# Two plain pairs instead of three ahead of the seven-product pairs in a feed-forward map, and the last activation sums signalled one by one

**Trace summary.** The page is one execution under the profiler, slowest core; times in us unless marked ns, Lnnn a source line. Parts: engine busy times, 40 slices in busy tenths (PEclk is TensorE's granted clock), DMA queues, the critical chain, the costliest instruction groups (busy, mean ns, idle before and its releaser), DMA issues.

```text
span 2778.4 us, 41312 instructions
## 1 busy us (share of the span) xinstructions
PE 2749.3 (99%) x16146; PEld 2327.7 (84%) x16146; DVE 1280.8 (46%) x2468; ACT 720.0 (26%) x1518; POOL 862.8 (31%) x697
## 2 busy tenths in 40 slices
PE   8999999999999999999999999999999999999998
PEld 6888877777777778787777799999899999998886
DVE  6431355536555644454444432343375555543224
ACT  5111122225555532222111221011232222221011
POOL 2433422202211222221122233535023444455240
PEclk9999999999999999999999999999999999999999
DMA  4323356553333234456555454243122222245221
GB/s 149 119 92 133 106 197 205 201 168 123 97 121 126 82 126 165 156 186 193 183 168 180 154 196 139 103 148 137 66 89 70 71 79 86 71 148 173 84 60 64
DMA packets 277776, 362.11 MB, mean 130 GB/s; under 512 B 28514, under 2 KB 172514, under 8 KB 277602
## 3 DMA queue, kind: packets, MB, share of 16 engines
q1 hardware_dynamic: 277602, 359.74, 39.0%
HBM read 257.24 MB, written 111.35 MB: 133 GB/s over the span
## 4 chain that ended last, share of the span: by engine, by line
PE 95%; DVE 2%; ACT 1%; issue 1%; DMA 1%; SPq 0%; ACTq 0%; DVEq 0%
PE psum L530 22%; PE psum L1318 14%; PE psum L2677 14%; PE psum L2046 13%; PE psum L555 10%; PE psum L1011 3%; PE psum L1037 2%; PE psum L2659 2%; PE psum L2079 2%; PE psum L2092 2%; PE psum L1999 1%; PE psum L2701 1%; PE psum L1432 1%; PE psum L1027 1%; PE psum L2085 1%; PE psum L989 1%
## 5 line engine op out<-in xcount | busy, mean ns | idle before, releaser
L356 POOL TENSOR_TENSOR w_h<-stage,ones 128x512 fp32r<-128x512 f32 x268 | 303.8, 1161 | 1336.3 <-PE psum L2046 414.1
L363 POOL TENSOR_TENSOR w_l<-stage,w_h 128x512 fp32r<-128x512 f32 x268 | 355.8, 1355 | 123.4 <-DVE acc L1159 118.7
L530 PE MATMUL psum<-w_h,xt_h 128*128 128x512 f32 x864 | 344.4, 399 | 2.9 <-POOL w_l L377 2.0
L530 PE MATMUL psum<-w_h,xt_l 128*128 128x512 f32 x864 | 342.6, 396 | 0.0
L530 PE MATMUL psum<-w_l,xt_h 128*128 128x512 f32 x864 | 342.5, 396 | 0.0
L2046 PE MATMUL psum<-xt_h,w_h 128*128 128x384 f32 x744 | 288.8, 388 | 0.1
L2046 PE MATMUL psum<-xt_h,w_l 128*128 128x384 f32 x744 | 244.6, 329 | 0.0
L2046 PE MATMUL psum<-xt_l,w_h 128*128 128x384 f32 x744 | 244.6, 329 | 0.0
L408 POOL TENSOR_TENSOR w_l<-stage,w_h 128x512 fp32r<-128x512 f32 x106 | 139.3, 1314 | 268.8 <-ACT w_h L2771 268.7
L1318 PE MATMUL psum<-w_h,xt_h 128*128 128x512 f32 x512 | 218.1, 426 | 0.0
L1318 PE MATMUL psum<-w_l,xt_h 128*128 128x512 f32 x512 | 202.1, 395 | 0.0
(11 more groups left out here) (300 smaller groups left out, 5584.3 us busy)
## 6 DMA issues: line engine op xcount, KB each, us to landing
stage<-in_w_in_dram SPq DMA_DIRECT2D x88, 512.0 KB, 5.7
proj<-edge SPq DMA_DIRECT2D x112, 256.0 KB, 2.0
out_dram<-acc SPq DMA_DIRECT2D x44, 512.0 KB, 3.5
stage<-in_w_gu_dram SPq DMA_DIRECT2D x88, 256.0 KB, 3.9
acc<-proj SPq DMA_DIRECT2D x82, 256.0 KB, 3.0
gates<-edge SPq DMA_DIRECT2D x32, 544.0 KB, 4.3
acc<-in_cache_k_dram SPq DMA_DIRECT2D x32, 512.0 KB, 5.7
acc<-in_cache_v_dram SPq DMA_DIRECT2D x32, 512.0 KB, 4.5
```

Of the source, the lines that this page charges most:

```text
L356: last = nc.gpsimd.tensor_tensor(w_h[s][:, a:b, :], src, one.unsqueeze(1).to_broadcast([128, b - a, WN]), ALU.mult)
L363: last = nc.gpsimd.tensor_tensor(w_l[s][:, a:b, :], stage[h][:, a - lo:b - lo, :], w_h[s][:, a:b, :].bitcast(F), ALU.subtract)
L530: last = nc.tensor.matmul(psum[:, bank, :], x, w[s][:, k, :], start=k == 0 and n == 0, stop=k == nk - 1 and n == len(passes) - 1)
```

**Old kernel.**

| | before |
|---|---|
| median of 3 runs | 2775.54 us (2775.37 to 2775.61) |
| profiled execution, its own time | 2780.18 us |
| its span in the profile | 2778.4 us |
| mean granted TensorE clock | 0.998 |

**Reference program.**

```python
D_MODEL = 1024
FFN_HIDDEN = 2816
def swiglu(x, w_gu, w_down):
    g, u = jnp.split(x @ w_gu, 2, axis=-1)
    return (jax.nn.silu(g) * u) @ w_down
...
hp = hp + merge_out(oa, orr, gr, g_a, g_b, b_gate[l], subln_g[l], lam_init, w_pa[l], w_pb[l], w_o[l])
hp = hp + swiglu(rms_norm(hp, norm_ffn_g[l]), w_gu[l], w_down[l])
```

**Change tried.** Three plain pairs in front become two, so one more pair of the 22 is a fast one. The four rounds of activation sums are laid out anew beside two pairs. Before, round k was summed behind steps (0, g), (0, h), (1, g), (1, h) and its low parts were made behind (0, h), (1, g), (1, h), (2, g). Now round 0 is summed behind (0, g); low 0 and sum 1 stand behind (0, h); low 1, sum 2, low 2 and sum 3 behind (1, g); and low 3 behind (1, h). The low parts of the last round are made in the order T2, T3, T1, T4 and signalled one by one. TensorE, which waited for all of them in front of the second product of the first fast pair, waits for each k of each T where it is first read. The banks of the last pair follow the new count of products.

```diff
-FRONT = 3
+FRONT = 2
...
     if n == PAIRS - 1:
-        return 4 + 2 * c + block if c < 2 else block
+        return (2 * (7 * (PAIRS - 2 - FRONT) + OPERANDS[False].index("S3")) + 2 * c + block) % 8
...
-    T_SUM_AT = {(0, "g"): 0, (0, "h"): 1, (1, "g"): 2, (1, "h"): 3}
-    T_LOW_AT = {(0, "h"): 0, (1, "g"): 1, (1, "h"): 2, (2, "g"): 3}
+    T_ORDER = ["T2", "T3", "T1", "T4"]
+    T_AT = {(0, "g"): [None], (0, "h"): [0], (1, "g"): [1, 2], (1, "h"): [3]}
...
             for c in range(2):
                 at = slice(HC * c, HC * (c + 1))
                 for k in range(4):
+                    if c == 0 and n == FRONT and x in T_ORDER:
+                        pe.wait_ge(t_step, 3 * k + 3 + (T_ORDER.index(x) if k == 3 else 0))
...
             product(n, "A11", "B11")
-            if n == FRONT:
-                pe.wait_ge(t_step, 12)
             product(n, "S2", "T2")
...
                     plain_gate(n)
-                    if (n, "g") in T_LOW_AT:
-                        high_sums(T_LOW_AT[n, "g"])
-                if plain(n) and name == "A22" and (n, "h") in T_LOW_AT:
-                    high_sums(T_LOW_AT[n, "h"])
+                    for k in T_AT.get((n, "g"), []):
+                        if k is not None:
+                            high_sums(k)
+                if plain(n) and name == "A22":
+                    for k in T_AT.get((n, "h"), []):
+                        high_sums(k)
...
             dve.wait_ge(t_step, 3 * k + 2)
-            for t in range(1, 5):
+            for name in T_ORDER:
+                t = int(name[1])
                 last = nc.vector.tensor_tensor(t_piece(t, k, True), t_sum(t, k), t_piece(t, k, False).bitcast(F), ALU.subtract)
-            last.then_inc(t_step, 1)
+                if k == 3 or name == "T4":
+                    last.then_inc(t_step, 1)
...
                 place = (n, {"A12": "g", "A22": "h"}.get(name)) if plain(n) else None
-                if place in T_LOW_AT:
-                    low_t(T_LOW_AT[place])
-                if place in T_SUM_AT:
-                    sum_t(T_SUM_AT[place])
+                for k in T_AT.get(place, []):
+                    if k is not None:
+                        low_t(k)
+                    if k != 3:
+                        sum_t(0 if k is None else k + 1)
```

**Predicted.** The prediction took TensorE to bound the kernel before, with VectorE as second limit. It summed -2.8 us saved, +13 us wait and +1.5 us restart to about +12 us: 2787.3 us, range 2783.0 to 2791.0.

**After the run.** Slower: a run takes 0.51% more time than it did.

The changed kernel takes 2789.61 us (median of 5 runs, 2788.71 to 2793.44) against 2775.61 us for the kernel before (5 runs beside it): 14.0 us slower, ratio 1.0051, 95% interval 1.0038 to 1.0063. The profiled execution took 2792.37 us, its span is 2790.5 us, 12.1 us over the span of before; the mean granted TensorE clock is 0.995 (0.998 before).

The account below looks back on a forecast made before the run.

Parts of the forecast that it names:

- The saving: On TensorE, turning one plain pair (23.8 us) into a fast one (21.1 us) was to remove 2.8 us.
- work and waits: VectorE from 2043.5 to pair 1's last multiplication, forecast at 46.3 us together, ending at 2089.8.
- the four rounds of sums: VectorE's four activation sums beside the plain pairs, forecast near 6.2 us each, 24.8 us.
- three rounds of low parts: VectorE's low parts ahead of pair 1's last multiplication, about 3.6 us a round, forecast at 10.7 us.
- three multiplications: VectorE's multiplications up to the last one of pair 1, forecast at 4.1 us together.
- the waits for ScalarE's casts: VectorE's waits for ScalarE in this stretch, forecast at about 4 us; round 2 has nothing to cover them.
- the weight sums: VectorE's weight sums at the start of the stretch from 2043.5, forecast at 2.7 us.
- the wait: TensorE, before the first fast pair's second product, was to stand some 13 us for VectorE.
- The signals one by one: Signalling the last round's low parts singly was to save only the tail of TensorE's wait.
- T2's last round: T2 of round 3 was to come about 1 us after pair 1's last multiplication.
- the restart: TensorE's slow restart behind its wait, added at 1.5 us as an estimate without a row.

**Why the prediction was right.**

The prediction was 2787.3 us, the measured time 2789.61 us; direction and mechanism held: VectorE's sums end too late, and TensorE stands.

- **The saving.** A plain pair takes 23.84 us of TensorE, a fast one 379.35 / 18 = 21.07 us. That the change is worth 2.8 us of TensorE work was right, and it is the whole of its worth.
- **The cause.** The main cause of the loss is VectorE. The activation sums that the fast pairs need are made by VectorE beside the plain pairs, and from the first weight sum to the multiplication that frees the second fast product it has 46.7 us of work and waits (2042.12 to 2088.80); the prediction had 46.3. That is not luck in the sum: the four rounds of sums took 24.8 us (24.8 forecast), three rounds of low parts 11.2 (10.7), three multiplications 4.2 (4.1), the waits for ScalarE's casts 4.4 (4), and the weight sums 2.7 (2.7); the rows overlap by some 0.6 us. TensorE gets to that point at 2075.9 and stands 12.93 us; the prediction had 13. With the four subtractions of each round left out, which takes some 12 us from VectorE, the wait shrank to 4.30 us and the kernel took 2781.63 us. With three plain pairs and all else of the change kept, there is no wait, and the time is that of the kernel before (ratio 1.0001, interval 0.9992 to 1.0011).
- **Not the order.** TensorE's wait names the multiplication with up of pair 1, which stands behind all sums in VectorE's list. Putting it ahead of the last sum and the last two rounds of low parts left the time where it was (ratio 1.0052 against 1.0051): the wait split into 2.67, 3.20 and 7.60 us, and the last two parts were for the sums' low parts themselves. The instruction that a wait names need not be its cause when its engine is busy almost throughout (all but 4.4 of the 46.7 us here).
- **The signals one by one.** The prediction said that they save only the tail of the wait. With three plain pairs they changed nothing, since the sums are ready in time anyway. With two, the last low part of all ended at 2094.10, while TensorE went on at 2088.85 and read the last round of T2 at 2091.17; had it still waited for all low parts in front of the second product, it would have stood some 5 us longer, an estimate from these rows that no run tried. The prediction put T2's last round about 1 us behind the multiplication; it came 2.4 us behind (2091.17 against 2088.80), and TensorE lost only about 0.1 us there because its matmuls were slow.
- **The term that was mis-sized** is the restart, put at 1.5 us without a row. The granted clock falls from 1.00 to 0.50 during the idle time and is back at 1.00 only about 6 us after work resumes; 27 matmuls took 6.5 us instead of 3.4, an excess of 3.1 us. Rows near to it were at hand: at the start of the kernel before, behind 8.2 us without a matmul, eight short ones and a wait of 2.0, the matmuls of 512 columns took 0.63 us up to 17.9 us and 0.40 from 18.3 us on. The profile gives the granted clock there as 1.00, so that it is the same effect is not shown. The Trainium skill, in TensorE: Matmul & The Clock Gate, Part 1, under "What's actually happening", says that "the default state is throttled, and activity releases the throttle"; the stretch of the wait agrees, with 0.50 late in it and 1.00 again behind the slow matmuls. With TensorE kept at work through the wait the clock stayed at 1.00 and the matmuls at 0.29 us; the stretch became 1.75 us shorter, not 3.1, because the faster matmuls then waited 0.94 us for the last sums.
- **The sum.** -2.8 + 12.9 + 3.1 = 13.2 us, against 13.45 us by which the stretch from the first fast pair to the last pair grew in the traces, one plain pair counted off, and 14.0 us between the medians. Counted from start to start of the matmuls the wait is 13.1 us, and the 0.1 us for T2 lies in the 3.1; that closes the sum to 13.4. The half microsecond to the medians is within the spread of the runs.

Not tried: whether the saving of 2.8 us shows in the time once the wait is gone altogether, with the sums made earlier or on another engine; and whether TensorE could take the products of the first fast pair that read no sum T (A12 with B21, S4 with B22) ahead of the second, a rival of order in TensorE's own list.

**What to carry to other kernels.**

Before taking out a stage of the busiest engine, add up what the other engines do beside it. Here the plain pairs hid 47 us and more of VectorE's work and waits, which ended only 1.9 us ahead of the first fast pair, and 23.8 us of cover were taken away for a gain of 2.8 us. And price an idle gap of TensorE from rows on both sides of it: the matmuls behind the gap may run at half clock and cost microseconds of their own.

**What the runs showed of the hardware.**

The granted clock fell within a short wait: behind 4.30 us of idling (the sums without subtractions) it was 0.50 and matmuls took 0.43 us, as behind 12.93 us. With the multiplication moved ahead, matmuls behind 2.67 us of idling still took 0.29 us, and those behind the next wait, 3.20 us, took 0.43.

In this stage VectorE's additions and subtractions took longer beside GpSimd's work. GpSimd's timeline in the changed kernel:

```profile
2044.91 1.64 POOL L408 TENSOR_TENSOR w_l<-gain,w_h 128x512 fp32r<-128x512 f32 x1 [5.31 <-ACT w_h L2771]
2046.51 1.77 POOL L408 TENSOR_TENSOR w_l<-stage,w_h 128x512 fp32r<-128x512 f32 x1
...
2078.16 1.28 POOL L408 TENSOR_TENSOR w_l<-stage,w_h 128x512 fp32r<-128x512 f32 x1 [20.28 <-ACT w_h L2771]
```

VectorE's group of four additions took 4.82 us at 2044.04, beside the first two rows, and 2.62 us at 2059.02 and 2069.58, in GpSimd's 20.28 idle us; a subtraction beside the third row took 1.78 us, its neighbours 0.71 to 0.72. The Trainium skill, in GPSIMD Engine Reference, Key points, says that GpSimd shares its SBUF interfaces with VectorE and contends with VectorE instructions that have two inputs in SBUF; the trace agrees.
